# A first layer norm in two parts: centred x is turned, scale and bias are applied behind the turn

### What is the reference?

```python
def layer_norm(x, g, b):
    xf = x.astype(jnp.float32)
    mu = jnp.mean(xf, -1, keepdims=True)
    var = jnp.mean(jnp.square(xf - mu), -1, keepdims=True)
    return ((xf - mu) * lax.rsqrt(var + LN_EPS) * g.astype(jnp.float32) + b.astype(jnp.float32)).astype(x.dtype)

def first_block(x, ln_in_g, ln_in_b, w_in, ...):      # x: (1, 256, 1024), float32
    x = layer_norm(x, ln_in_g, ln_in_b)               # the norm that is changed
    for l in range(2):
        proj = jnp.einsum('bsd,de->bse', x, w_in[l])
        (na_q, na_k, na_v, ...) = jnp.split(proj, split_points, axis=-1)
        ... # neighbourhood, differential and latent attention, gates, branches
        x = layer_norm(DN_ALPHA * x + mix, ln1_g[l], ln1_b[l])
        ... # gated FFN and a further norm
    return x                                          # two layers of another block follow
```

### Which lines change?

- x of th 1 is loaded ahead of the weights, and the spread scale and bias vectors (512 KB each) are loaded behind the third column block instead of at the start. A small tile `norm0` (128x16) brings scale and bias with the features on the partitions.
- VectorE only centres x and multiplies it with 1/std (`centre`), TensorE turns that, and ScalarE applies scale and bias to the turned blocks (four activations a quarter into `prob`), then rounds them into `xTh`; VectorE takes the rest from `prob`.
- The first four weight pieces are loaded, split and waited for in halves of 1,024 columns (two feature tiles).
- The turn of th 1 stands inside the first column block of th 0 instead of the second.
- VectorE applies scale and bias to x itself in the neighbourhood attention (`scale_x`).
- 14 instead of 18 products with the identity stand behind the second turn; GpSimd's first bias load waits for four split pieces.

```diff
+    def load_lead(src):
+        i = n["piece"]
+        slot = i % RING
+        dst = m.raw[:, slot, :].rearrange("p (k w) -> p k w", k=4)
+        if i >= RING:
+            SP.wait_ge(s.w_lo, i - RING + 1)
+        SP.dma_start(dst[:, 0:2], src[:, 0:2]).then_inc(k.leads[slot], 16)
+        for j in (2, 3):
+            SP.dma_start(dst[:, j], src[:, j]).then_inc(k.raws[slot], 16)
+        n.up("piece")
...
-        load_piece(w1[:, 0:4, 0:512], 4, 512)
         if not L:
             SP.dma_start(m.x[:, 1, :], t["x"][0, P:S, :]).then_inc(s.x_in2, 16)
-        load_piece(w1[:, 4:8, 0:512], 4, 512)
-        for j in range(1, 5):
+            for j in range(2):
+                for kt in (0, 4):
+                    load_lead(w1[:, kt:kt + 4, j * 512:j * 512 + 512])
+        for j in range(2 * (L == 0), 5):
             load_cols(j * 512, 512)
+            if not L and j == 2:
+                SP.dma_start(m.vec[:, 0:D], t["ln_g"][0:1, :].broadcast_to([P, D])).then_inc(s.vec, 16)
+                SP.dma_start(m.vec[:, D:2 * D], t["ln_b"][0:1, :].broadcast_to([P, D])).then_inc(s.vec, 16)
...
+    PO.wait_ge(s.w_hi, 4)
     load_bias(0)
...
+    def turn_x(th, n4, ready=None, centred=False):
+        if centred:
+            n.up("normed")
+            PE.wait_ge(s.centred, n.up("centred"))
...
-                PE.wait_ge(s.w_lo, i0 + i + 1)
+                PE.wait_ge(s.lead_lo if lead else s.w_lo, i0 + i + 1)
             for j in range(count):
+                if lead and th == 0 and j == 2:
+                    PE.wait_ge(s.w_lo, i0 + i + 1)
...
-            for n4, count in ((0, 4), (1, 18)):
-                turn_x(0, n4)
+            for n4, count in ((0, 4), (1, 14)):
+                turn_x(0, n4, centred=True)
                 identity_products(count)
 
         def x_ready_turn(th, kt):
             x_ready(th, kt)
-            if kt == 7:
+            if L and kt == 7:
                 for n4 in range(2):
                     turn_x(1, n4)
 
-        for i, (j, th, before) in enumerate(((0, 0, x_ready), (1, 0, x_ready_turn), (0, 1, x_ready), (1, 1, None))):
-            for width in half((1, L, "n", j), th, (4, 4), 512, xT, before=before):
+        def x_ready_centred(th, kt):
+            x_ready(th, kt)
+            if not L and kt in (5, 6):
+                turn_x(1, kt - 5, centred=True)
+        for i, (j, th, before) in enumerate(((0, 0, x_ready_centred), (1, 0, x_ready_turn), (0, 1, x_ready), (1, 1, None))):
+            for width in half((1, L, "n", j), th, (4, 4), 512, xT, before=before, lead=not L):
...
+    def split_lead(h):
+        i = n["split"]
+        slot, o = i % RING, slice(h * PIECE // 2, (h + 1) * PIECE // 2)
+        AC.wait_ge((k.raws if h else k.leads)[slot], (32 if h else 16) * (i // RING + 1))
+        AC.activation(m.whi[:, i, o], m.raw[:, slot, o], ACT.Copy).then_inc(s.w_hi if h else s.lead_hi, 1)
+        n.up("split", h)
+    def turn_hi_scaled(th, n4):
+        y = m.prob[:, 2 * th + n4].rearrange("p t (k s) -> p (t k) s", k=2)
+        AC.wait_ge(s.turned, n.up("turned"))
+        for kt in range(4):
+            c = 4 * n4 + kt
+            a = AC.activation(y[:, kt, :], ps[:, 4 + 2 * th + n4, kt * P:(kt + 1) * P], ACT.Identity,
+                              bias=m.norm0[:, 8 + c:9 + c], scale=m.norm0[:, c:c + 1])
+        a.then_inc(s.scaled, 1)
+        AC.wait_ge(s.scaled, n.up("scaled"))
+        AC.activation(m.xTh[:, 4 * n4:4 * n4 + 4, th * P:(th + 1) * P], y, ACT.Copy).then_inc(s.turn_hi, 1)
...
-    AC.dma_start(m.vec[:, 0:D], t["ln_g"][0:1, :].broadcast_to([P, D])).then_inc(s.vec, 16)
-    AC.dma_start(m.vec[:, D:2 * D], t["ln_b"][0:1, :].broadcast_to([P, D])).then_inc(s.vec, 16)
+    AC.dma_start(m.norm0[:], t["norm0"]).then_inc(s.norm0_in, 16)
...
-            split_to(1)
-            turn_hi(0)
-            split_to(4)
+            split_lead(0)
+            AC.wait_ge(s.norm0_in, 16)
+            turn_hi_scaled(0, 0)
+            split_lead(1)
+            turn_hi_scaled(0, 1)
+            for h in (0, 1, 0):
+                split_lead(h)
+            turn_hi_scaled(1, 0)
+            split_lead(1)
+            turn_hi_scaled(1, 1)
+            for h in (0, 1):
+                split_lead(h)
         catch(1, L, "n", 0)
-        turn_hi(1)
+        if L:
+            turn_hi(1)
...
+    def split_lead(h):
+        i = n["split"]
+        slot, o = i % RING, slice(h * PIECE // 2, (h + 1) * PIECE // 2)
+        DV.wait_ge(s.w_hi if h else s.lead_hi, i + 1)
+        DV.tensor_tensor(m.wlo[:, i, o], m.raw[:, slot, o], m.whi[:, i, o].bitcast(F32),
+                         ALU.subtract).then_inc(s.w_lo if h else s.lead_lo, 1)
+        n.up("split", h)
+    def centre(th):
+        DV.wait_ge(s.rstd, n.up("rstd"))
+        for n4 in range(2):
+            x = m.x[:, th, n4 * 512:n4 * 512 + 512]
+            DV.tensor_scalar(x, x, m.mv[:, th, 0:1], m.small[:, th:th + 1], ALU.subtract, ALU.mult).then_inc(s.centred, 1)
+    def turn_lo_scaled(th, n4):
+        h = m.xTh[:, 4 * n4:4 * n4 + 4, th * P:(th + 1) * P]
+        DV.wait_ge(s.turn_hi, n.up("turn_hi"))
+        DV.tensor_tensor(m.xTl[:, 4 * n4:4 * n4 + 4, th * P:(th + 1) * P],
+                         m.prob[:, 2 * th + n4].rearrange("p t (k s) -> p (t k) s", k=2), h.bitcast(F32),
+                         ALU.subtract).then_inc(s.turn_lo, 1)
+    def scale_x():
+        DV.wait_ge(s.vec, 32)
+        for i, op in enumerate((ALU.mult, ALU.add)):
+            for th in range(2):
+                a = DV.tensor_tensor(m.x[:, th], m.x[:, th], m.vec[:, i * D:(i + 1) * D], op)
+                if i:
+                    a.then_inc(s.normed, 2)
+            if not i:
+                then(a)
...
-            DV.wait_ge(s.vec, 32)
-            apply(0)
-            split_to(n0 + 1)
-            turn_lo(0)
-            split_to(n0 + 2)
             DV.wait_ge(s.x_in2, 16)
-            for n4 in range(2):
-                stats(1, n4)
-            split_to(n0 + 4)
-            apply(1)
+            stats(1, 0)
+            centre(0)
+            stats(1, 1)
+            split_lead(0)
+            turn_lo_scaled(0, 0)
+            split_lead(1)
+            turn_lo_scaled(0, 1)
+            centre(1)
+            for h in (0, 1, 0):
+                split_lead(h)
+            turn_lo_scaled(1, 0)
+            split_lead(1)
+            turn_lo_scaled(1, 1)
+            for h in (0, 1):
+                split_lead(h)
         split_to(n0 + 4)
-        turn_lo(1)
+        if L:
+            turn_lo(1)
...
         catch(1, L, "na", 0, 0, ahead=SPLIT - 1)
+        if not L:
+            scale_x()
...
+    t["norm0"] = np.concatenate([i[n].reshape(8, P).T for n in ("ln_in_g", "ln_in_b")], 1)
```

More of the change, by code:

```diff
@@ L46 @@
     ("bn", [P, 2, 2, 6], F32), ("mv", [P, 2, 2], F32), ("rs", [P, 8, 2], F32), ("ri", [P, 8, 2], F32),
-    ("negm", [P, 4, 2, 2], F32), ("pcol", [P, 32], F32), ("lamc", [P, 2], F32),
+    ("negm", [P, 4, 2, 2], F32), ("pcol", [P, 32], F32), ("lamc", [P, 2], F32), ("norm0", [P, 16], F32),
 )
 SEMS = (
-    "raw0", "raw1", "raw2",
+    "raw0", "raw1", "raw2", "lead0", "lead1", "lead2", "lead_hi", "lead_lo", "norm0_in", "centred", "scaled",
     "w_hi", "w_lo", "w_used",
@@ L71 @@
 Tensors = namedtuple("Tensors", [n for n, _, _ in SBUF] + ["ps", "down", "cw", "sgw", "brow", "xTh", "xTl"])
-Kernel = namedtuple("Kernel", "nc t out m s raws free size first after call bank halves seen")
+Kernel = namedtuple("Kernel", "nc t out m s raws leads free size first after call bank halves seen")
 class Count(defaultdict):
@@ L153, in build @@
         s = Sems(*[ctx.enter_context(nc.semaphore(name)) for name in SEMS])
-        k = Kernel(nc, t, out, m, s, (s.raw0, s.raw1, s.raw2), (s.free0, s.free1, s.free2), size, first, after, call,
+        k = Kernel(nc, t, out, m, s, (s.raw0, s.raw1, s.raw2), (s.lead0, s.lead1, s.lead2), (s.free0, s.free1, s.free2), size, first, after, call,
                    {}, [], {})
@@ L471, in turn_quarter @@
         return n.up("turn_lo")
-    def turn_x(th, n4, ready=None):
-        if ready:
+    def turn_x(th, n4, ready=None, centred=False):
+        if centred:
+            n.up("normed")
+            PE.wait_ge(s.centred, n.up("centred"))
+        elif ready:
             bank, nth = k.bank[ready, th]
@@ L495, in turn_blocks, with half @@
             mm.then_inc(s.turned, 1)
-    def half(name, th, kts, width, stat, toff=0, before=None):
+    def half(name, th, kts, width, stat, toff=0, before=None, lead=False):
         i0, b = k.first[name], next_bank(name, th)
```

### What does the profiler show before the change?

How to read it: one execution, slowest core, us unless ns; L and a number is a source line. 1 busy time by engine, 2 the same in 40 slices (tenths; PEclk the granted TensorE clock), 3 DMA queues, 4 the chain that set the end, 5 groups by cost and what they waited for, 6 DMA issues and landing times.

```text
span 1458.2 us, 19709 instructions
## 1 busy us (share of the span) xinstructions
PE 1438.4 (99%) x7731; PEld 1209.4 (83%) x7731; DVE 1038.7 (71%) x1417; ACT 810.0 (56%) x1159; POOL 64.8 (4%) x100
## 2 busy tenths in 40 slices
PE   6999999999999999999999999999999999999999
PEld 5888887888888788887888888788888888888888
DVE  5656885855557655885866556877988878788886
ACT  3556644444544555744354444677665567776563
POOL 2000000000000000000010000210000012000000
PEclk9999999999999999999999999999999999999999
DMA  8654643576565654552756655336566635456651
GB/s 297 214 181 142 223 144 127 168 237 191 175 206 197 201 161 155 189 173 87 226 182 223 202 186 193 125 110 219 166 191 201 224 123 171 129 181 199 200 186 58
DMA packets 172476, 261.08 MB, mean 179 GB/s; under 512 B 9312, under 2 KB 111360, under 8 KB 172128
## 3 DMA queue, kind: packets, MB, share of 16 engines
q1 hardware_dynamic: 170944, 254.13, 53.5%
q0 software_dynamic: 1152, 4.65, 1.0%
q10 hardware_dynamic: 288, 1.05, 0.2%
HBM read 256.65 MB, written 1.05 MB: 177 GB/s over the span
## 4 chain that ended last, share of the span: by engine, by line
PE 85%; DVE 8%; ACT 3%; issue 1%; POOL 1%; DMA 1%; SPq 0%; DVEq 0%; ACTq 0%
PE ps L441 16%; PE ps L512 10%; PE ps L514 10%; PE ps L513 10%; PE ps L442 9%; PE ps L411 6%; PE ps L415 6%; PE ps L413 6%; DVE wlo L1658 3%; PE ps L444 2%; ACT whi L1168 1%; PE ps L469 1%; DVE x L1677 1%; DVE x L1675 1%; DMA raw<-in_w_in 1%
## 5 line engine op out<-in xcount | busy, mean ns | idle before, releaser
L1658 DVE TENSOR_TENSOR wlo<-raw,whi 128x2048 fp32r<-128x2048 f32 (+1 forms) x238 | 528.5, 2230 | 224.1 <-ACT whi L1168 224.1
L1168 ACT ACTIVATE whi<-raw 128x2048 fp32r<-128x2048 f32 (+1 forms) x238 | 442.3, 1867 | 151.4 <-PE ps L514 54.3
L441 PE MATMUL ps<-xT,whi 128*128 128x512 f32 x1008 | 356.5, 395 | 0.0
L442 PE MATMUL ps<-xT,wlo 128*128 128x256 f32 x1152 | 311.2, 280 | 0.0
L512 PE MATMUL ps<-whi,xT 128*128 128x512 f32 (+3 forms) x640 | 250.5, 391 | 4.1 <-DVE xT L1684 1.6
L514 PE MATMUL ps<-whi,xT 128*128 128x512 f32 (+3 forms) x640 | 242.0, 378 | 0.0
L513 PE MATMUL ps<-wlo,xT 128*128 128x512 f32 (+3 forms) x640 | 241.4, 377 | 0.0
L441 PEld LDWEIGHTS ps<-xT,whi 128*128 128x128 f32 x1008 | 189.1, 188 | 42.3
L442 PEld LDWEIGHTS ps<-xT,wlo 128*128 128x128 f32 x1152 | 217.4, 189 | 6.1
L512 PEld LDWEIGHTS ps<-whi,xT 128*128 128x128 f32 x640 | 120.3, 188 | 27.6 <-issue 4.5
L514 PEld LDWEIGHTS ps<-whi,xT 128*128 128x128 f32 x640 | 120.2, 188 | 22.6
(11 more groups left out here) (236 smaller groups left out, 1943.7 us busy)
## 6 DMA issues: line engine op xcount, KB each, us to landing
raw<-in_w_in SPq DMA_DIRECT2D x124, 512.0 KB, 4.6
raw<-in_w_ffn_in SPq DMA_DIRECT2D x88, 512.0 KB, 4.9
raw<-in_w_up SPq DMA_DIRECT2D x88, 512.0 KB, 4.8
raw<-in_w_ffn_out SPq DMA_DIRECT2D x44, 512.0 KB, 4.4
raw<-in_w_down SPq DMA_DIRECT2D x44, 512.0 KB, 4.5
raw<-in_w_branch SPq DMA_DIRECT2D x24, 512.0 KB, 4.6
raw<-in_w_out SPq DMA_DIRECT2D x16, 512.0 KB, 4.3
raw<-in_w_o SPq DMA_DIRECT2D x16, 512.0 KB, 4.6
```

Of the source, the lines that this page charges most:

```text
L441: PE.matmul(ps[:, b, :], hi, m.xT[:, kt], start=kt == 0, stop=False)
L442: mm = PE.matmul(ps[:, b, 0:S], lo, m.xTh[:, kt], start=False, stop=False)
L1168: AC.activation(m.whi[:, i % SPLIT, 0:w], m.raw[:, slot, 0:w], ACT.Copy).then_inc(s.w_hi, 1)
L1658: DV.tensor_tensor(m.wlo[:, i % SPLIT, 0:w], m.raw[:, slot, 0:w], m.whi[:, i % SPLIT, 0:w].bitcast(F32), ALU.subtract).then_inc(s.w_lo, 1)
```

### What were the times without the change?

| what | value |
|---|---|
| time, median of 3 runs | 1459.55 us (1459.24 to 1459.56) |
| span of the profiled execution | 1458.2 us |
| PE busy | 1438.4 us, 99% |
| DVE busy | 1038.7 us, 71% |
| ACT busy | 810.0 us, 56% |
| PE busy in 8 to 12, 12 to 16, 16 to 20, 20 to 24, 24 to 28 us | 3.42, 2.77, 3.33, 3.42, 4.00 us of 4 |
| PE busy in 32 to 40, 40 to 60, 60 to 80 us | 8.00 of 8, 20.00 of 20, 19.85 of 20 us |
| granted TensorE clock in all of these | 1.00 |

### What was predicted before the run?

TensorE was taken as the bound past the first 30 us. From 1459.55 us, a start gain of 3.9 us and 0.5 us lost to late passes gave 1456.2 us, range 1454.2 to 1458.8.

### What happened to the run time?

Change in run time: +0.22%.

The changed kernel took 1462.43 us (median of 12 runs, 1461.37 to 1464.98) against 1459.55 us of the kernel before (12 runs, 1459.24 to 1459.80): ratio 1.0022, 95% interval 1.0015 to 1.0029. It is slower by 2.9 us; the forecast was 3.35 us faster.

What follows compares the result with a forecast made beforehand.

Steps and rivals of the forecast that it cites:

- The late passes: 4.6 us of work, taken as 0.5 us of cost: Neighbourhood attention: four VectorE passes of about 1.15 us each, 4.6 us, mostly hidden in 6.49 us idle; 0.5 us lost.
- The rival that was named: First attention group: late passes delay maxima, TensorE waits 4.6 us, start gains only 2: 1462.2 us; any slower result 0.06.
- A start gain of 3.9 us: Start phase: the second token half starts near 25.4 us instead of 29.32, a gain of 3.9 us.
- The forecast of 25.4 us: Start of the second token half on TensorE, claimed near 25.4 us instead of 29.32.
- Its own terms (22.5, 1.2 and 1.4): Start phase: ScalarE's work ends at 22.5 us, then VectorE's 1.2 us and the last 1.4 us of products.
- The first half piece: Start of the kernel: first half piece of weights estimated at 7.3 us, at 319 GB/s.
- A turned quarter: ScalarE in the start phase: four small scalings plus one copy, about 1.8 us a quarter, four quarters in all.
- ScalarE, taken as never idle: Start phase: ScalarE needs 8 x 1.0 + 4 x 1.8 = 15.2 us in all, to 22.5 us.
- the 2.6 that were taken: Behind ScalarE's last work in the start phase: VectorE's 1.2 us plus the last 1.4 us of products.
- The view that ScalarE's chain sets the end of this phase: Start phase: ScalarE's half splits and turned quarters become the chain, 15.2 us in all, ending at 22.5 us.

### Why was the prediction wrong?

**The main cause.** The late scaling of x, four VectorE passes of 1,024 columns placed ahead of the first attention group's maxima, made the kernel slower. With the passes cut to one column and all else of the change kept it took 1459.36 us, level with the 1459.27 us of the kernel before on the same chip; with them in full 1462.43 us (1459.55 before it). They took 4.83 us and delayed maxima, exponentials and three weight splits by 3.9 us. TensorE felt it twice: 1.2 us waiting for a split, and 1.43 us waiting for the 16 transfers of window values, which SyncE could only issue after the ring buffers that these splits free.

**The late passes: 4.6 us of work, taken as 0.5 us of cost.** This step failed. The work was sized well (1.22 us a pass against an estimate of 1.15), its place was not. I read idle time of 6.49 us on VectorE "shortly behind" the place, from 61.9 to 68.5 us in the kernel before; the passes stand at 46.5 us, ahead of a chain that reaches TensorE. The rival that was named (the maxima are delayed and TensorE waits the whole 4.6 us) had the mechanism, and its 1462.2 us came within 0.3 us of the time, but by luck in its terms: the waits were some 2.6 us and the start gained 0.6, not 2. Moved into that idle time the passes cost VectorE's chain nothing, but at first the kernel took 1464.49 us: they also hold the buffer that a 1 MB load of gate biases waits for, and when this was released at 68 us the last window transfer took 5.5 us instead of 2.0, TensorE waited 2.9 us for it, and its clock fell behind the wait. With the load held until the window transfers had landed, and GpSimd's small loads one piece earlier, the kernel took 1458.23 us with every pass in it, level with the 1459.23 us of the kernel before on that chip (interval 0.9985 to 1.0003). The Trainium skill, "DMA: Bandwidth & Descriptors", Queues, rings and completion order, says that a DMA engine goes round the queue rows it has work for, packet by packet, so a small transfer shares its engines with whatever stands in another queue. The 2.0 and 5.5 us agree with that. The next weight pieces were issued 0.64 us behind the last window transfer in both cases, so the 3.5 us more came with the gate load.

**A start gain of 3.9 us.** This failed too: 0.63 us was measured (the second token half starts at 29.57 us instead of 30.20; 28.91 to 29.51 in four further traces with the same order of splits and turns). I also misread the start before: 29.32 us is the last feature tile of the first half, behind the turns. The forecast of 25.4 us was missed by 4.2 us. Its own terms (22.5, 1.2 and 1.4) add up to 25.1, so 4.5 us are to be explained, of which three terms make 4.0. The first half piece was split from 8.90 us, not 7.3 (1.6 us). A turned quarter took 2.05 us from the first scaling to the start of the next split (9.87 to 11.92), not 1.8, and four of them 1.0 us more. And ScalarE, taken as never idle, stood 1.43 us behind a turn that TensorE's program has after its wait for the second piece. With the turns ahead of that wait this idle time went and the kernel took 1457.26 us instead of 1458.23 (interval against the kernel before 0.9975 to 0.9995). The rest of the 4.5 us lies behind ScalarE's last split, where 3.2 us (26.34 to 29.57) stand for the 2.6 that were taken. The view that ScalarE's chain sets the end of this phase held.

**What the sum left out.** GpSimd's bias load now waits for four split pieces and is issued at 26.65 us, 0.9 us later than before, together with the spread vectors (issued from 24.60 us). The small load that VectorE needs ahead of its next split landed at 38.5 us (1.7 us later), and TensorE waited 0.9 us for that split. So the gain of 0.63 us was a loss of 0.38 us by 42.98 us. With the load one piece earlier that wait was gone.

**Sum of the loss.** The changed kernel is behind by 0.38 us at 43 us, 1.88 at the second group's scores, 3.17 at the first window product: the 3.1 us of the spans.

### What carries over to other kernels?

Idle time only hides work that stands in it: for each instruction that is moved, list what follows it on its engine, and follow that through the other engines to the next transfer that is issued. Then list what its completion releases (a buffer, a load) and what that will run beside; here one wait on a load that nobody needed yet was worth 4.8 us, in the traces half of it as TensorE's wait and half as its slower clock behind that. An earlier start is worth what the slowest feeder of the phase allows, so order each engine's program so that this feeder never waits behind another's wait.

### What did the hardware show beyond that?

The clock: in the profiled execution of the changed kernel TensorE was granted less for a short while behind its wait of 1.92 us. Windows of it; the columns are the window, its length, the busy time of TensorE's matmuls and weight loads, VectorE, ScalarE and GpSimd, the granted clock, the transfers' share and GB/s:

```profile
20.00:22.00 2.00, 2.00 (x8) 1.63 (x7) 0.58 (x2) 1.97 (x5) 0.00 (x0) 0.50 0.88 271
22.00:24.00 2.00, 2.00 (x9) 1.58 (x8) 1.40 (x2) 1.97 (x6) 0.00 (x0) 0.83 0.64 248
```

0.50 is the lower level, 1.2 of 2.4 GHz; single products there stand 0.43 us apart instead of 0.23. It cost nothing in this place: from the first product behind the wait to the first of the fourth piece (17.84 to 26.71 us) took 8.87 us. With the passes cut to one column the same stretch took 8.88 us (17.19 to 26.07) at clock 1.00, its waits for weights 1.4 us longer; three further versions with the same wait of 1.9 us kept the clock at 1.00 too and took 8.87 or 8.88 us. The work was fed by ScalarE, and a slower TensorE only waited less.

Later, it did cost time. With the passes behind the second group's maxima, the bias load earlier and the gate load not held back, TensorE stood 2.84 us for the window transfers, and the clock was 0.50 from 72 to 78 us. From the first group's window products to the second's took 15.2 us (72.00 to 87.24), with no wait in between. At clock 1.00 it took 12.4 us, both with the passes cut (69.62 to 82.05) and with the gate load held back (68.87 to 81.30). As TensorE waited for nothing, these 2.8 us are the clock's; 6 us at half the clock give 3 us, an estimate. In the version before, with a wait of 2.90 us, the clock fell for less time and the same stretch took 14.0 us (73.56 to 87.60). Behind the changed kernel's wait of 1.43 us it stayed at 1.00 and the stretch took 12.4 us (73.32 to 85.74).

The half splits took 1.06 and 0.98 us against 1.92 for a whole one, and four scalings of 128 columns 1.48 us where one copy of 512, also out of PSUM, takes 0.6. So two halves cost ScalarE hardly more than a whole (2.04 against 1.92 us), while four scalings cost 0.9 us more than one copy; how much of that is the number of instructions and how much the scale and bias wasn't tried. The changed kernel's runs spread over 3.6 us, those of before over 0.56; what makes them spread was not tried.
